# Another order of the experts in a weight-streaming mixture-of-experts kernel

**Profiler page.** One profiled execution on the slowest core, in us unless ns is written; L12 is line 12 of the kernel. 1 busy time (PEld: TensorE's weight loads), 2 busy tenths in 40 slices (PEclk: granted clock), 3 DMA queues, 4 the chain that ended last, 5 costly groups with the idle time before them and its releaser, 6 DMA issues. The chain is left out here.

```text
span 2721.7 us, 63799 instructions
## 1 busy us (share of the span) xinstructions
PE 2493.1 (92%) x26210; PEld 1693.5 (62%) x26210; DVE 1208.6 (44%) x2780; ACT 689.9 (25%) x1427; POOL 448.8 (16%) x550
## 2 busy tenths in 40 slices
PE   7999999999989959999999489999999499999894
PEld 6888788788845536777776284555445377654452
DVE  3134333433455552222222266566565455544445
ACT  4223322322230002333333265335320000000002
POOL 0112111111122102222222220000011022211112
PEclk9999999999999969999999799999999699999997
DMA  6323223223164359999999940010143699999998
GB/s 268 116 92 117 99 85 123 101 70 121 48 243 155 126 229 410 406 414 414 415 414 414 385 155 32 16 46 31 48 186 132 272 413 415 414 415 415 415 415 321
DMA packets 126857, 640.04 MB, mean 235 GB/s; under 512 B 18272, under 2 KB 30976, under 8 KB 70736
## 3 DMA queue, kind: packets, MB, share of 16 engines
q1 hardware_dynamic: 94960, 539.66, 50.0%
q0 software_dynamic: 17024, 54.54, 5.4%
q10 hardware_dynamic: 14688, 43.08, 4.0%
HBM read 575.27 MB, written 61.95 MB: 234 GB/s over the span
## 5 line engine op out<-in xcount | busy, mean ns | idle before, releaser
L1713 PE MATMUL PS<-wt,xT 128*32 128x256 f32 x11648 | 684.0, 385 | 51.3 <-DMA wt<-in_w 26.6
L1713 PEld LDWEIGHTS PS<-wt,xT 128*32 128x32 f32 x11648 | 433.3, 111 | 266.2 <-issue 48.1
L1728 PE MATMUL PS<-wt,hidT 128*32 128x256 f32 x5824 | 356.2, 383 | 9.9 <-issue 7.3
L723 PE MATMUL PS<-hT,slab 128*128 128x256 f32 x1280 | 296.2, 386 | 6.3 <-DVE low L616 3.5
L1876 DVE STREAM_TRANSPOSE xT<-xg 128x256 f32<-128x256 f32 x186 | 82.9, 446 | 493.0 <-PE PS L1713 470.1
L1728 PEld LDWEIGHTS PS<-wt,hidT 128*32 128x32 f32 x5824 | 216.4, 111 | 113.4 <-issue 13.6
L723 PEld LDWEIGHTS PS<-hT,slab 128*128 128x128 f32 x1280 | 239.9, 192 | 43.0 <-issue 6.5
L436 POOL TENSOR_SCALAR prob<-prob,inv 128x640 f32<-128x640 f32 (+2 forms) x80 | 130.1, 1626 | 662.7 <-DVE inv L631 662.7
L1639 ACT ACTIVATE u<-PS 128x128 f32<-128x128 f32 x186 | 51.5, 277 | 721.9 <-PE PS L1713 707.4
L1606 POOL DMA_INDIRECT xg<-h_d,ib x192 | 188.1, 979 | 151.0 <-POOL ib L1603 151.0
L514 ACT ACTIVATE prob<-prob,low 128x640 f32<-128x640 f32 (+2 forms) x160 | 117.6, 735 | 300.2 <-DVE low L616 300.2
(11 more groups left out here) (287 smaller groups left out, 2773.5 us busy)
## 6 DMA issues: line engine op xcount, KB each, us to landing
wt<-in_w SPq DMA_DIRECT2D x256, 1024.0 KB, 29.4
wt<-in_w2s SPq DMA_DIRECT2D x128, 1024.0 KB, 29.9
aw<-in_ada_w SPq DMA_DIRECT2D x48, 1024.0 KB, 5.0
ys_d<-y ACTq DMA_DIRECT2D x184, 128.0 KB, 5.4
slab<-in_slabs SPq DMA_DIRECT2D x24, 512.0 KB, 3.4
tab<-in_tables SPq DMA_DIRECT2D x8, 1408.0 KB, 7.3
ys_d<-zero POOLq DMA_DIRECT2D x4, 2560.0 KB, 9.5
x_d<-x_p ACTq DMA_DIRECT2D x18, 512.0 KB, 4.9
```

Source lines behind the costliest of these rows:

```text
L723: mm = pe.matmul(W[HALF[n]], slab[m][:, k, :], hT[:, k, c * PW:(c + 1) * PW], start=(k == 0), stop=(k == KD - 1))
L1713: mm = t.matmul(PS[32 * g:32 * g + 32, UP, 0:QD], xT[:, k * 32:k * 32 + 32], wt[b][:, q, c * 1024 + g * QD:c * 1024 + g * QD + QD], start= ...
L1728: mm = t.matmul(PS[32 * g:32 * g + 32, DOWN, 0:QD], hT_[:, k * 32:k * 32 + 32], wt[b][:, q, c * 1024 + g * QD:c * 1024 + g * QD + QD], sta ...
```

**Old kernel.**

| what | value |
|---|---|
| time, median of 3 runs | 2723.66 us (2723.5 to 2724.72) |
| the profiled execution: its own time, its span | 2723.5 us, 2721.7 us |
| mean granted TensorE clock | 0.957 of full speed |
| PE (TensorE) busy | 2493.1 us, 92% of the span |
| PE idle until weights landed, up products (L1713 <- wt<-in_w) | 26.6 us in 19 waits |
| bytes moved by DMA | 640.04 MB |
| DMA rate in the slices of 68.04 us from 1021 to 1497 us (layer 0's MoE) | 410, 406, 414, 414, 415, 414, 414 GB/s |
| the same from 2177 to 2654 us (layer 1's MoE) | 413, 415, 414, 415, 415, 415, 415 GB/s |
| weight chunks: issues, median time from issue to landing | 256 and 128, 29.4 us (w13) and 29.9 us (w2s) |

**Task.**

```python
def hier_moe(xt, w_group, b_group, w_expert, b_expert, w1, w3, w2):
    # top-1 of 4 groups, then top-2 of its 8 experts; 32 experts in all
    ...
    eids = g_sel * EXPERTS_PER_GROUP + e_idx
    ...
    def expert_block(args):
        xb, e = args
        hdn = jax.nn.silu(xb @ w1[e]) * (xb @ w3[e])
        return hdn @ w2[e]
    ...
    return jax.ops.segment_sum(y, tok, num_segments=N)
```

**Modification.** The order in which sort positions go to places, in groups of four from place 3 on: before, (16, 30, 3, 17), (15, 29, 4, 18), ... (10, 24, 9, 23); after, (3, 16, 17, 30), (4, 15, 18, 29), ... (9, 10, 23, 24). Places 0 to 2 and 31 stay. The table of places on the chip (the four `iota`) is written to match. Strips, bytes and instructions per strip are the same.

```diff
-PLACES = [*range(FIXED), *(k for i in range(7) for k in (16 - i, 30 - i, 3 + i, 17 + i)), LAST]
+PLACES = [*range(FIXED), *(k for i in range(7) for k in (3 + i, 16 - i, 17 + i, 30 - i)), LAST]
...
-                        for o, (base, step) in enumerate(((16, -1), (30, -1), (3, 1), (17, 1))):
+                        for o, (base, step) in enumerate(((3, 1), (16, -1), (17, 1), (30, -1))):
                             g.iota(csi[:, C_PERM + FIXED + o:C_PERM + EXPERTS - 1:4], pattern=[[step, 7]], base=base,
                                    channel_multiplier=0).then_inc(k_io, 1)
```

**Estimate beforehand.** The prediction took the weight stream to bound both MoE layers from mid-layer on. 2723.7 us before, plus 15 for layer 0 and 3 for layer 1, gave 2742; it forecast 2741 us, range 2731 to 2748.

**Outcome.** New time over old: 1.008, so slower.

The kernel with the new order took 2745.5 us (2745.07 to 2747.13) against 2724.19 us before, both medians of four runs: 21.3 us slower, ratio 1.008 with a 95% interval of 1.0067 to 1.0093. The profiled execution has a span of 2743.0 us against 2721.7; the mean granted clock is 0.952 against 0.957.

What follows compares the result with a forecast made beforehand.

Steps and rivals of the forecast that it cites:

- the weight stream sets the end of both layers: Both MoE layers: weights stream almost without pause at 406 to 415 GB/s, so from mid-layer on they set its end.
- nothing is gained back by the queue: Both MoE layers: time in which no weights are in flight is not regained.
- the slot comes free 15.54 us earlier than before: Layer 0: the largest expert's ring slot comes free at 1106.55 instead of 1122.09 us, 15.54 us earlier.
- the weights ahead of it have landed at 1090: Layer 0: transfers now ending with place 6, issued by 1064.6 us, land about 25.5 us later, at 1090.
- 15 us for layer 0: Layer 0: the stream stands some 18 us, other traffic fills perhaps 3, so the layer loses 15 us.
- The fill by other traffic: Layer 0: rows and results that travel anyway fill perhaps 3 us of the stream's some 18 us standstill.
- the later groups bring no further gap: Groups after the first: same strips in nearly the same cycle, so no further gap is expected.
- +3 us for layer 1: Layer 1: a gap of 4 to 8 us, less perhaps 3 us for a shorter tail, counted as +3 us.
- a gap of 4 to 8 us: Layer 1: last transfers ahead land at 2234 to 2238 us, the slot comes free at 2240.07; gap 4 to 8 us.
- The 3 us for the tail: Layer 1's end: one-strip experts at places 29 and 30 shorten the tail behind the last weights by perhaps 3 us.
- The sum, 2742 us: Whole kernel: 2723.7 us before, plus 15 for layer 0 and 3 for layer 1, gives 2742 us.
- The way to the other side: Both layers: hidden stream slack makes the early gap good, only shorter tails remain, 2718 us; faster was given 0.06.

**Why the prediction was right.**

The cause, outright: the largest expert now stands where few weight loads are queued behind it yet, and the weight stream runs dry before its ring slot comes free. It has ten strips in layer 0, 51.8 us of TensorE at 5.18 us each. Its slot comes free 15.5 us sooner than before, but the loads issued by then end with place 6 instead of place 8: two experts' weights fewer, about 35 us of stream (an estimate: six chunks of 1024 KB each at 415 - 52 = 363 GB/s). That leaves some 19 us, and the stream stood for about 20, from 1088 to 1108 us in layer 0; in layer 1 the missing bytes are worth another 5.7 us. The kernel was 21.3 us slower (ratio 1.008, 1.0067 to 1.0093); giving the new order to the first of seven groups alone cost 21.8 us, and exchanging only the largest expert with one three strips shorter in layer 0, with the rest of the new order kept, brought the kernel to 1.0005 of the time before (0.9996 to 1.0015).

- That the weight stream sets the end of both layers, so that lost stream is lost time: right. Count as missing stream the time in which the missing bytes would have moved at 415 GB/s. Layer 0's products take 16.5 us more, for 17.6 - 1.1 = 16.5 us of missing stream. In this order and three others (only the first of the seven groups changed; the largest expert at place 4; the largest exchanged with one of seven strips) the lost time follows the missing stream within 1.5 us. Stretches of 25 us without a gap stand at 410 to 418 GB/s in all of them and before, so nothing is caught up behind a gap. The Trainium skill, page "HBM Reference", section "Specifications (TRN2)", says that a core that streams alone gets about 425 GB/s, bounded by its 16 DMA engines; the trace comes near that.
- That nothing is gained back by the queue: right. SyncE issues each chunk only behind its semaphore wait, in order, so while it waits 40.5 us for the slot of place 3 (longest wait before: 26.5 us) nothing else goes out. The Trainium skill, page "DMA: Bandwidth & Descriptors", section "Anatomy of one DMA — SWDGE (gpsimd) path", says that a semaphore wait is made by the issuing sequencer ahead of dispatch and that the DMA engines only consume their queues. SyncE's weight queue in this trace behaves alike: from 1090 to 1105 us it moves no packet, and 52 GB/s of other traffic are left.
- That the slot comes free 15.54 us earlier than before, at 1106.55 us: right, it was issued into at 1106.37. That the weights ahead of it have landed at 1090: right to about 2 us, the stream falls off between 1085 and 1090, by the rates at about 1088.
- 15 us for layer 0: a little small; its products take 16.5 us more and end 16.2 later. The stream stood for about 20 us instead of 18. The fill by other traffic was put at 3 us; 52 GB/s over 20 us are 2.5 us of stream.
- That the later groups bring no further gap: right. After the change all other stretches of 25 us from 1050 to 1525 and from 2200 to 2650 us stand at 412 to 418 GB/s.
- +3 us for layer 1, from a gap of 4 to 8 us less 3 for a shorter tail behind the last weights: too small, 5.1 measured (3.7 in the layer's products, 1.4 behind them). The gap was right, 5.7 us of missing stream. The 3 us for the tail are the term that was mis-sized. From the end of the last weight issue to the end of the last product it did go from 34.8 to 32.0 us, but part of this is only that the last issue came later. In the two orders with the new end and no gap in layer 1 (the largest expert at place 4, and at place 15), that issue ends 1.0 to 1.4 us later after the layer's first product, and the layer's products take 1.5 us less. With the gap they take 3.7 us more under the new end and 5.1 under the old. So the new end was worth about 1.5 us, not 3.
- What the sum left out is the part behind layer 1's last product: from there to the end it took 1.4 us more. The residual loads (xa_c<-x_d) that this part needs are issued 26.0 us ahead of the last product's end (2668.19 to 2694.15) instead of 33.7 us (2640.47 to 2674.22). With only the first group changed they are issued 34.0 us ahead, and this part still takes 48.5 us, 1.0 more than the 47.5 before; so the later loads are not most of it, and its cause stays open.
- The sum, 2742 us, and the forecast, 2741, are 3.5 and 4.5 us under the measured 2745.5, inside the range of 2731 to 2748. The mechanism held; each term that missed made the sum too small.
- The way to the other side, slack in the stream that makes the gap good: it fell. The first wait of TensorE for weights in layer 0 moved from 1487.52 to 1394.01 us: the lead that the landed weights had was used up earlier, and from there to the layer's end TensorE waited 11.7 us for the weights of its up products, against 1.6 in the whole layer before. The shorter tail that this way counted on in layer 0 as well was 0.5 us there (29.0 to 28.5 from the end of the last weight issue to the end of the last product).

**What to carry to other kernels.**

Where a ring feeds an engine and both are near their limit, compare each long item with what is already queued behind it at that moment: an item of 51.8 us needs that much transfer in flight or waiting for free slots, and here there was less of it at the start of the stage than a few items later. Against the order with the longest item at place 5, place 3 cost 21 us, place 4 9 us, and place 15 under 2 us, which is not clear of the noise. Look for such a gap in the rate of the transfers, not in the consumer's idle time: here TensorE was fully busy throughout the gap and waited for the first time some 290 us later. With the old cycle behind the same gap it waited after some 50 us, and the kernel lost as much.
